# One of four weight sums of a gate/up job moved from GpSimd to VectorE

## Chip, cores and metric

The kernel runs on one core of one Trainium2 chip. The metric is the device time of one execution in microseconds, the median of several runs. The time before is 2522.84 us, the median of three runs (2516.26 to 2530.31).

## What is computed

One inference step of a small decoder trunk: two layers, each a mixer (multi-scale retention in the first, gated delta rule in the second) between two half-step SwiGLU feed-forward networks (FFNs). 512 prompt tokens and 8 sample tokens share the weights, so the kernel works on 520 columns.

```python
D_MODEL, D_FF, DEPTH = 1024, 2816, 2
def _swiglu(x, w_gu, w_down):
    a, b = jnp.split(x @ w_gu, 2, axis=-1)
    return (jax.nn.silu(a) * b) @ w_down
...
for i in range(DEPTH):
    x = x + 0.5 * _swiglu(_rmsnorm(x, norm_g[i, 0]), ffn_gu[i, 0], ffn_down[i, 0])
    hn = _rmsnorm(x, norm_g[i, 1])
...
    x = x + m
    x = x + 0.5 * _swiglu(_rmsnorm(x, norm_g[i, 2]), ffn_gu[i, 1], ffn_down[i, 1])
```

All is float32. The change touches the four FFNs alone.

## The kernel before

Every weight and activation is split into a high and a low part (float32r), and each product is made of three matmuls: high by high, high by low, low by high. ScalarE writes the high part (a copy, line 1768), VectorE the low part (raw minus high, line 2217).

An FFN is a list of 42 jobs, numbered j. A gate/up job (kind G) makes one tile of 128 hidden units: gate and up, 520 columns each. A down job (kind D) adds two output tiles of 128. Jobs 0 to 4 are gate/up; from 5 on, down and gate/up alternate until job 36; 37 is gate/up again, and 38 to 41 are down. Jobs 0 and 1 are computed whole. The other 20 gate/up jobs use a Strassen-like scheme of seven block products (numbered 1 to 7) in place of eight, for which blocks of the weights must be added up first: four sums per job, named 1, 3, 2 and 4 in the order in which GpSimd makes them (`block_sum`; lines 807, 809, 813, 817). Sums 3 and 2 are written over the raw weights, 1 and then 4 into a small tile `mixed` that two jobs use in turn. So the third sum of the order, 2, must wait until VectorE has split the raw block A, and 4 until VectorE has split what sum 1 left in `mixed`.

The blocks of a job are split in groups: A (raw blocks for products 1 and 2), 1, 2, L (two blocks for products 7 and 4) and 4 (for product 3). TensorE makes the products in the order 1, 2, 6, 5, 7, 3 (twelve matmuls each), and product 4 within the next job. Product 6 accumulates on product 1 and needs ScalarE's copy m1 of it; 7 accumulates on 6 and needs the copy u2; 3 accumulates on 5 and needs the copy m5. These copies are line 1798; SiLU is line 1802, the high part of the hidden tile line 1812. On VectorE, lines 2259, 2264 and 2269 add the products up, 2274 (2292 after a whole job) scales the gate, 2278 the SiLU, 2283, 2288 and 2297 make the hidden tile, 2302 is its low part, and 2308 adds a down job to x.

Every engine has its own queue, written out by hand as a loop over the jobs; counting semaphores tie the queues together (`blk_sum` counts GpSimd's sums, `blk_high` and `blk_low` the two parts). In GpSimd's queue, job j holds sums 2 and 4 of job j + 1 and sums 1 and 3 of job j + 2. On ScalarE and VectorE, a gate/up job that follows another one splits group 4 of its own weights; one that follows a down job has its 2, L and 4 split by VectorE at its own start, and the high parts of them by ScalarE in the down job before. SyncE's queue loads the weights of job j + 3 into the slot of job j (three slots: `raw` two, `raw_third` one) once the last group of job j, group 4, has its low part.

Of the kernel before, what the change touches and what calls it, by code (L numbers as in the profile page):

```python
# [104 lines left out]
GROUP_BLOCKS = {"A": (0, 1), "1": (2,), "2": (3,), "4": (4,)}  # L105
WHOLE = 2
WHOLE_BLOCKS = ({"A": (2, 3), "L": (6, 7)}, {"L": (0, 1), "A": (4, 5)})
SUMS = "1324"


def is_gate(j):
# [8 lines left out]
def nth(j):  # L120

    return JOBS[j][1] - WHOLE
# [228 lines left out]
def build(nc, a, outs):  # L351
    with ExitStack() as ctx:
# [53 lines left out]
        gains_turned = sem("gains_turned")  # L406
        gains_ready = sem("gains_ready")
        f_landed = [sem(f"f_landed{n}") for n in range(3)]
        blk_sum, blk_high, blk_low = sem("blk_sum"), sem("blk_high"), sem("blk_low")
        ffn_t, ffn_v, ffn_a = sem("ffn_t"), sem("ffn_v"), sem("ffn_a")  # L410
        xg_ready, xb_high, xb_low = sem("xg_ready"), sem("xb_high"), sem("xb_low")
        xt_ready, xc_high, xc_low = sem("xt_ready"), sem("xc_high"), sem("xc_low")
# [234 lines left out]
            return SPLITS_BEFORE[NJ] * f + SPLITS_BEFORE[j] + (groups_of(j).index(group) + 1 if group else len(groups_of(j)))  # L647

        def blocks_summed(f, j, n):
            return 4 * ((NG - WHOLE) * f + nth(j)) + SUMS.index(n) + 1  # L650

        def job_landed(f, j):
            return 32 * (len(range(j % 3, NJ, 3)) * f + j // 3 + 1)
# [129 lines left out]
        def _(pool):  # L783
# [14 lines left out]
            def block_sum(f, j, n):  # L798

                r_, s_ = raw_blocks(j), mixed_block(j)  # L800
                a11, a12, a21, a22 = r_[:, 0, :, 0, :], r_[:, 0, :, 1, :], r_[:, 1, :, 0, :], r_[:, 1, :, 1, :]
                tt = nc.gpsimd.tensor_tensor
                if n == "1":
                    pool.wait_ge(f_landed[j % 3], job_landed(f, j))
                    if products_before(f, j, 2):
                        pool.wait_ge(blk_low, blocks_split(*products_before(f, j, 2), "4"))
                    m_ = tt(s_, a21, a22, ALU.add)
                if n == "3":
                    m_ = tt(a21, a11, a21, ALU.subtract)
                if n == "2":  # L810
                    pool.wait_ge(blk_low, blocks_split(f, j, "A"))
                    pool.wait_ge(blk_sum, blocks_summed(f, j, "1"))
                    m_ = tt(a11, s_, a11, ALU.subtract)  # L813
                if n == "4":
                    pool.wait_ge(blk_low, blocks_split(f, j, "1"))
                    pool.wait_ge(blk_sum, blocks_summed(f, j, "2"))
                    m_ = tt(s_, a12, a11, ALU.subtract)
                m_.then_inc(blk_sum, 1)

            def before_ffn(f):  # L820
# [4 lines left out]
            def ffn(f):  # L825
                for j in range(NJ + 1):
                    nxt = after(f, j) if j < NJ else None
                    nxt2 = after(*nxt) if nxt else None
                    if nxt and is_gate(nxt[1]) and not is_whole(nxt[1]):
                        block_sum(*nxt, "2")  # L830
                        block_sum(*nxt, "4")
                    if j > LATE:
                        square_added(NORM_OUT[f], 2 * (j - LATE - 1))
                    if nxt2 and is_gate(nxt2[1]) and not is_whole(nxt2[1]):
                        block_sum(*nxt2, "1")
                        block_sum(*nxt2, "3")
                    if j > LATE:
                        square_added(NORM_OUT[f], 2 * (j - LATE - 1) + 1)
                    if f == 2 and j == LATE + 1:
                        pool.wait_ge(ffn_t, FFN_T(f"4.{GATE_AT[-1]}", f))  # L840
                        gdn_consts()
# [873 lines left out]
        def _(act):  # L1715
# [40 lines left out]
            def block_split(f, j, group):  # L1756

                if not is_gate(j) or group in "AL":
                    act.wait_ge(f_landed[j % 3], job_landed(f, j))
                if is_gate(j) and group != "A" and not is_whole(j):  # L1760
                    act.wait_ge(blk_sum, blocks_summed(f, j, {"L": "3"}.get(group, group)))
                if j == 0 and f in (1, 3):
                    act.wait_ge(parts_done, mixer_done(f, group == "L"))
                for b in blocks_of(j, group):
                    use = last_use(f, j, b)
                    if use:
                        act.wait_ge(ffn_t, FFN_T(*use))
                nc.scalar.activation(split_ends(wh, j, group), split_from(j, group), ACT.Copy).then_inc(blk_high, 1)  # L1768
# [13 lines left out]
            def ffn(f):  # L1782
# [31 lines left out]
                for j in range(NJ):  # L1814
                    p, gate_before = j - 1, is_gate(j - 1)
                    nxt = after(f, j)
                    ending, m = j > LATE, j - LATE - 1

                    def high(groups):
                        for group in groups:  # L1820
                            if nxt and group in groups_of(nxt[1]):
                                block_split(*nxt, group)

                    if is_whole(j):
                        if j:
                            silu(p)
                            h_high(p)
                        else:
                            high("L")
                        for t in MIXED_IN[f][j]:  # L1830
                            x_split(f, t)
                        if j:
                            high("A12")
                        else:
                            high("A")
                            root_of(NORM_IN[f])
                            nc.scalar.activation(table[:], eps[:], ACT.Silu)
                        continue
                    if is_gate(j):
                        if is_whole(p):  # L1840
                            block_split(f, j, "L")
                        copy(j, "m1", 1, 0)
                        if gate_before:
                            silu(p)
                            block_split(f, j, "4")
                        high("A")
                        copy(j, "u2", 6, 1)
                        if gate_before:
                            h_high(p)
                        copy(j, "m5", 5, 3)  # L1850
                        high("x12Lyz")
                        continue
                    if gate_before:
                        high("A")
                        silu(p)
                        high("1x")
                        h_high(p)
                        high("2L4yz")
                        continue
                    high("Ax")  # L1860
                    if ending:
                        tile_done(f, 2 * m)
                    high("1Ly")
                    if j == NJ - 1 and f in (0, 2):
                        first_slot(f)
                    if ending and f == 3:
                        y_copied(2 * m)
                    high("2")
                    if ending:
                        tile_done(f, 2 * m + 1)  # L1870
                    high("z")
# [301 lines left out]
        def _(dve):  # L2173
# [64 lines left out]
            def ffn(f):  # L2238
# [71 lines left out]
                for j in range(NJ + 1):  # L2310
# [4 lines left out]
                    def low(groups):  # L2315
                        for group in groups:
                            if nxt and group in groups_of(nxt[1]):
                                block_split(*nxt, group)

                    if j and not gate_before:  # L2320
                        down_added(p)
                    if is_whole(j):
                        if j:
                            whole_scaled(p)
                        else:
                            low("L")
                        todo = MIXED_IN[f][j]
                        for n, t in enumerate(todo):
                            x_mixed(f, t)
                            if n:  # L2330
                                x_split(f, todo[n - 1])
                            elif j:
                                silu_scaled(p)
                                whole_product(p)
                        if todo:
                            x_split(f, todo[-1])
                        if j:
                            h_low(p)
                            low("A12")
                        else:  # L2340
                            low("A")
                            dve.wait_ge(ssq_root, NORM_IN[f] + 1)
                            nc.vector.reciprocal(rinv[:], rinv[:]).then_inc(ssq_inv, 1)
                            dve.wait_ge(ssq_inv, NORM_IN[f] + 1)
                            mixer_stored(f)
                        continue
                    if is_gate(j):
                        if not gate_before:
                            block_split(f, j, "2")
                            block_split(f, j, "L")  # L2350
                            block_split(f, j, "4")
                        if is_whole(p):
# [14 lines left out]
                        if is_gate(j + 1):  # L2367
                            upper_second(j)
                            gate_scaled(j)
                            low("2L")  # L2370
                            continue
                        low("2y")
                        upper_second(j)
# [666 lines left out]
```

## Time and profile before

| | us |
|---|---|
| median of three runs | 2522.84 (2516.26 to 2530.31) |
| profiled execution | 2517.19 |
| its span on the core | 2515.6 |
| TensorE busy | 2454.7 |
| VectorE busy | 1789.2 |
| ScalarE busy | 1086.5 |
| GpSimd busy | 766.8 |

The profile shows one execution. Its engines are PE (TensorE matmul), PEld (TensorE weight load), DVE (VectorE), ACT (ScalarE), POOL (GpSimd) and SP (SyncE). Times in a timeline are microseconds from the span's start. A bracket behind an instruction says how long its engine was idle before it, and which instruction ended that idle time. Matmuls overlap, so 0.28 us of one matmul is its length and not its share of the time.

### The profile page before, as it was taken

What the parts mean: (1) busy time and instruction counts of PE and PEld (TensorE: products, weight loads), DVE (VectorE), ACT (ScalarE), POOL (GpSimd) and SP (SyncE); (2) the same over time, 40 slices, a digit from 0 to 9 for tenths busy, and PEclk for the clock granted to TensorE, in tenths of its full rate; (3) what the DMA queues carried; (4) which work ended last, traced back from release to release, by engine and by line L of the source; (5) the groups of instructions that cost most, each with busy time, mean ns of one, the idle gap of its engine ahead of it and who ended that gap; (6) DMA issues with size and microseconds to landing.
All of it is one profiled execution on the core that took longest, in us unless ns stands there. A gap on an engine that the chain in (4) does not pass through costs nothing.

```text
span 2515.6 us, 48517 instructions
## 1 busy us (share of the span) xinstructions
PE 2454.7 (98%) x19615; PEld 2364.2 (94%) x19615; DVE 1789.2 (71%) x2568; ACT 1086.5 (43%) x1790; POOL 766.8 (30%) x627
## 2 busy tenths in 40 slices
PE   6999999999999999999999999999999999999997
PEld 6999999898989889999999999989998998999997
DVE  7877776646464688777797777686557756977774
ACT  5444443424242454444554444453433345444443
POOL 3433321202020234333243333303520353433331
PEclk8999999999999999999999999999999999999999
DMA  4333333524252423333323333321122111233331
GB/s 120 101 102 101 101 101 131 183 99 180 98 184 85 159 76 93 101 101 101 118 77 98 99 99 108 108 85 37 52 79 80 37 51 55 84 101 101 101 94 60
DMA packets 295881, 247.96 MB, mean 99 GB/s; under 512 B 9940, under 2 KB 276364, under 8 KB 295664
## 3 DMA queue, kind: packets, MB, share of 16 engines
q1 hardware_dynamic: 281312, 197.32, 26.1%
q0 software_dynamic: 14352, 47.58, 5.4%
q8 instruction: 157, 2.57, 0.4%
q14 instruction: 60, 0.49, 0.1%
HBM read 218.81 MB, written 26.05 MB: 97 GB/s over the span
## 4 chain that ended last, share of the span: by engine, by line
PE 91%; DVE 6%; ACT 2%; issue 1%; DMA 0%; SPq 0%; POOLq 0%; ACTq 0%; POOL 0%; DVEq 0%
PE ps L1594 32%; PE ps L1615 19%; PE ps L1226 18%; PE ps L1410 5%; PE ps L1033 3%; PE ps L1651 2%; PE ps L1121 1%; PE ps L1130 1%; PE ps L1144 1%; PE ps L1354 1%; PE ps L1420 1%; PE ps L1076 1%; DVE wl L2217 1%; PE ps L1391 1%; DVE parts L2205 1%
## 5 line engine op out<-in xcount | busy, mean ns | idle before, releaser
L1594 PE MATMUL ps<-xch,wh 128*128 128x260 f32 x2240 | 634.5, 283 | 2.3 <-ACT kept L1798 1.3
L1594 PE MATMUL ps<-xch,wl 128*128 128x260 f32 x2240 | 634.5, 283 | 0.0
L1594 PE MATMUL ps<-xcl,wh 128*128 128x260 f32 x2240 | 631.5, 282 | 0.0
L1594 PEld LDWEIGHTS ps<-xch,wh 128*128 128x128 f32 x2240 | 422.6, 189 | 5.3 <-issue 2.2
L1594 PEld LDWEIGHTS ps<-xcl,wh 128*128 128x128 f32 x2240 | 421.5, 188 | 0.0
L1594 PEld LDWEIGHTS ps<-xch,wl 128*128 128x128 f32 x2240 | 420.9, 188 | 0.0
L1226 PE MATMUL ps<-xh,wh 128*128 128x260 f32 x1280 | 267.4, 290 | 1.5 <-DVE rot L2457 0.8
L2217 DVE TENSOR_TENSOR wl<-raw,wh 128x1024 fp32r<-128x1024 f32 (+1 forms) x200 | 261.7, 1332 | 9.8 <-ACT wh L1768 9.8
L1226 PE MATMUL ps<-xl,wh 128*128 128x260 f32 x1280 | 258.3, 283 | 0.0
L1226 PE MATMUL ps<-xh,wl 128*128 128x260 f32 x1280 | 258.1, 283 | 0.0
L1615 PE MATMUL ps<-hh,more_h 128*128 128x260 f32 x1152 | 231.9, 282 | 1.3 <-DVE x L2308 1.3
L1615 PE MATMUL ps<-hl,more_h 128*128 128x260 f32 x1152 | 231.7, 282 | 0.0
L1615 PE MATMUL ps<-hh,more_l 128*128 128x260 f32 x1152 | 231.4, 282 | 0.0
L1798 ACT ACTIVATE kept<-ps 128x260 f32<-128x260 f32 x240 | 92.6, 386 | 313.5 <-PE ps L1594 313.5
L1226 PEld LDWEIGHTS ps<-xh,wh 128*128 128x128 f32 x1280 | 198.4, 190 | 15.0 <-issue 10.2
L813 POOL TENSOR_TENSOR raw<-mixed,raw 128x512 f32<-128x512 f32 x56 | 75.4, 1347 | 436.2 <-DVE wl L2217 436.2
L1226 PEld LDWEIGHTS ps<-xl,wh 128*128 128x128 f32 x1280 | 199.0, 190 | 0.0
L1226 PEld LDWEIGHTS ps<-xh,wl 128*128 128x128 f32 x1280 | 198.9, 190 | 0.0
L1768 ACT ACTIVATE wh<-raw 128x1024 fp32r<-128x1024 f32 (+1 forms) x200 | 172.9, 893 | 29.3 <-POOL raw L813 24.8
L1720 ACT ACTIVATE wh<-raw 128x2048 fp32r<-128x2048 f32 x50 | 95.7, 1913 | 204.9 <-PE ps L1226 144.6
L1615 PEld LDWEIGHTS ps<-hh,more_h 128*128 128x128 f32 x1152 | 178.1, 189 | 1.6 <-DVE wl L2217 1.6
L1615 PEld LDWEIGHTS ps<-hh,more_l 128*128 128x128 f32 x1152 | 177.3, 188 | 0.0
(430 smaller groups left out, 5257.1 us busy)
## 6 DMA issues: line engine op xcount, KB each, us to landing
raw<-in_ffn_gu_dram SPq DMA_DIRECT2D x128, 512.0 KB, 5.0
raw_third<-in_ffn_gu_dram SPq DMA_DIRECT2D x48, 512.0 KB, 5.1
raw<-in_ret_w_in_dram SPq DMA_DIRECT2D x48, 512.0 KB, 4.4
raw<-in_ffn_down_dram SPq DMA_DIRECT2D x80, 256.0 KB, 2.9
s_ring<-in_state_ret_dram POOLq DMA_DIRECT2D x32, 512.0 KB, 6.4
out_dram<-s_ring POOLq DMA_DIRECT2D x32, 512.0 KB, 3.4
raw<-in_gdn_w_in_dram SPq DMA_DIRECT2D x32, 512.0 KB, 5.2
raw_third<-in_ffn_down_dram SPq DMA_DIRECT2D x48, 256.0 KB, 2.9
```

What stands on the lines that cost most here:

```text
L813: m_ = tt(a11, s_, a11, ALU.subtract)
L1033: m_ = nc.tensor.matmul(ps[:, 2 * q + h, 0:HALF], w_, v[:, kt0 + t, h * HALF:(h + 1) * HALF], start=b_, stop=e_)
L1076: m_ = nc.tensor.matmul(o, rk[:, t, jb * P:(jb + 1) * P], rq[:, t, jb * P:SEQ], start=t == 0, stop=t == 1)
L1226: m_ = nc.tensor.matmul(ps[:, 2 * q + h, 0:HALF], w_, v[:, t, h * HALF:(h + 1) * HALF], start=t == 0 and n == 0, stop=t == KT - 1 and n == 2)
L1410: m_ = nc.tensor.matmul(ps[:, bank, h * P:(h + 1) * P], left[:, h, :], right[:, h, :], start=True, stop=True)
L1594: m_ = nc.tensor.matmul(o, w_, r_, start=m in (1, 2, 5) and t == 0 and n == 0, stop=t == KP - 1 and n == 2, skip_group_check=m in (3, 4, 6 ...
L1615: m_ = nc.tensor.matmul(o[:, h, :], w_, r_[:, t, h * HALF:(h + 1) * HALF], start=b_, stop=e_)
L1651: m_ = nc.tensor.matmul(to_[:, h, :], w_, r_, start=n == 0 and i == 0, stop=n == KT - 1 and i == 2)
L1720: nc.scalar.activation(wh[:, s, :], raw[:, s, :], ACT.Copy).then_inc(w_high, 1)
L1768: nc.scalar.activation(split_ends(wh, j, group), split_from(j, group), ACT.Copy).then_inc(blk_high, 1)
L1798: nc.scalar.activation(kept[:, slot, :], ps[:, bank_of(j, m), 0:HALF], ACT.Copy).then_inc(ffn_a, FFN_A.did(f"{name}.{j}"))
L2217: nc.vector.tensor_tensor(split_ends(wl, j, group), split_from(j, group), split_ends(wh, j, group).bitcast(F32), ALU.subtract).then_inc(bl ...
```

## The change

GpSimd makes sums 1, 3 and 2 only. Sum 4 is made by VectorE in a new function `fourth_sum`, which waits for the low part of group 1 and for GpSimd's sum 2, and counts in a semaphore of its own, `blk_fourth`, on which ScalarE's high part of group 4 waits. In a gate/up job after a down job it stands between the low parts of 2 and L of the same job. Where the next job is a gate/up job, it stands at the end of the job, behind the low parts of the next job's 2 and L (in job 1, behind its 2). ScalarE's high part of group 4 of a gate/up job after a down job moves from the end of the down job into the gate/up job, behind the copy m1.

```diff
-SUMS = "1324"
+SUMS = "132"
...
-        blk_sum, blk_high, blk_low = sem("blk_sum"), sem("blk_high"), sem("blk_low")
+        blk_sum, blk_fourth, blk_high, blk_low = sem("blk_sum"), sem("blk_fourth"), sem("blk_high"), sem("blk_low")
...
         def blocks_summed(f, j, n):
-            return 4 * ((NG - WHOLE) * f + nth(j)) + SUMS.index(n) + 1
+            return (NG - WHOLE) * f + nth(j) + 1 if n == "4" else 3 * ((NG - WHOLE) * f + nth(j)) + SUMS.index(n) + 1
...
-                if n == "4":
-                    pool.wait_ge(blk_low, blocks_split(f, j, "1"))
-                    pool.wait_ge(blk_sum, blocks_summed(f, j, "2"))
-                    m_ = tt(s_, a12, a11, ALU.subtract)
...
                         block_sum(*nxt, "2")
-                        block_sum(*nxt, "4")
...
-                    act.wait_ge(blk_sum, blocks_summed(f, j, {"L": "3"}.get(group, group)))
+                    act.wait_ge(blk_fourth if group == "4" else blk_sum, blocks_summed(f, j, {"L": "3"}.get(group, group)))
...
                         if gate_before:
                             silu(p)
-                            block_split(f, j, "4")
+                        block_split(f, j, "4")
...
-                        high("2L4yz")
+                        high("2Lyz")
...
+                    def fourth_sum(c):
+                        if is_gate(c) and not is_whole(c):
+                            r_ = raw_blocks(c)
+                            dve.wait_ge(blk_low, blocks_split(f, c, "1"))
+                            dve.wait_ge(blk_sum, blocks_summed(f, c, "2"))
+                            tt(mixed_block(c), r_[:, 0, :, 1, :], r_[:, 0, :, 0, :], ALU.subtract).then_inc(blk_fourth, 1)
...
-                            low("A12")
+                            low("A1")
+                            low("2")
+                            fourth_sum(j + 1)
...
                             block_split(f, j, "2")
+                            fourth_sum(j)
                             block_split(f, j, "L")
                             block_split(f, j, "4")
...
                             low("2L")
+                            fourth_sum(j + 1)
```

## Rows read from the trace of the kernel before

**Rows 1.** The page: span, and busy time, share and instructions of each engine.

```profile
span 2515.6 us, 48517 instructions
...
PE 2454.7 (98%) x19615; PEld 2364.2 (94%) x19615; DVE 1789.2 (71%) x2568; ACT 1086.5 (43%) x1790; POOL 766.8 (30%) x627
```

**Rows 2.** Table by stretches: busy us and instructions (x) by engine, TensorE's clock, DMA.

```profile
90.00:330.00 240.00, 240.00 (x2004) 240.00 (x2004) 185.92 (x258) 106.13 (x184) 85.30 (x62) 1.00 0.35 101
```

**Rows 3.** Groups of instructions: count | busy us, mean ns | idle before, releaser.

```profile
L2217 DVE TENSOR_TENSOR wl<-mixed,wh 128x512 fp32r<-128x512 f32 x160 | 110.5, 690 | 4.9 <-ACT wh L1768 4.9
...
L817 POOL TENSOR_TENSOR mixed<-raw 128x512 f32<-128x512 f32 x56 | 72.6, 1296 | 46.2 <-DVE wl L2217 45.1
```

**Rows 4.** Timeline (start us, length us, line, operation), VectorE, one alternating pair of jobs.

```profile
235.22 3.06 DVE L2217 TENSOR_TENSOR wl<-raw,wh 128x512 fp32r<-128x512 f32 x2
238.21 0.68 DVE L2217 TENSOR_TENSOR wl<-mixed,wh 128x512 fp32r<-128x512 f32 x1
...
241.36 0.69 DVE L2217 TENSOR_TENSOR more_l<-raw,more_h 128x512 fp32r<-128x512 f32 x1 [2.13 <-ACT more_h L1768]
```

**Rows 5.** Timeline, GpSimd and ScalarE, the same pair of jobs.

```profile
234.21 1.30 POOL L807 TENSOR_TENSOR mixed<-raw_third 128x512 f32<-128x512 f32 x1 [0.80 <-DMA raw_third<-in_ffn_gu_dram]
235.46 1.75 POOL L809 TENSOR_TENSOR raw_third<-raw_third 128x512 f32<-128x512 f32 x1
...
236.11 0.39 ACT L1798 ACTIVATE kept<-ps 128x260 f32<-128x260 f32 x1 [1.02 <-PE ps L1594]
238.97 0.39 ACT L1798 ACTIVATE kept<-ps 128x260 f32<-128x260 f32 x1 [2.47 <-PE ps L1594]
```

**Rows 6.** Timeline, VectorE, jobs 2 to 4 of the second FFN.

```profile
933.83 1.29 DVE L2217 TENSOR_TENSOR wl<-raw_third,wh 128x512 fp32r<-128x512 f32 x1 [1.85 <-ACT wh L1768]
935.04 0.69 DVE L2292 TENSOR_TENSOR ps<-ps,rinv 128x520 f32<-128x520 f32 x1
935.65 1.69 DVE L2217 TENSOR_TENSOR wl<-raw_third,wh 128x1024 fp32r<-128x1024 f32 x1
...
940.22 1.22 DVE L2217 TENSOR_TENSOR wl<-raw,wh 128x1024 fp32r<-128x1024 f32 x1
...
943.89 3.54 DVE L2217 TENSOR_TENSOR wl<-raw,wh 128x512 fp32r<-128x512 f32 x2 [0.36 <-ACT wh L1768]
...
950.66 1.21 DVE L2217 TENSOR_TENSOR wl<-raw,wh 128x1024 fp32r<-128x1024 f32 x1
...
954.33 2.42 DVE L2217 TENSOR_TENSOR wl<-raw,wh 128x512 fp32r<-128x512 f32 x2 [0.36 <-ACT wh L1768]
```

**Rows 7.** Timeline, GpSimd, jobs 2 to 4 of the second FFN.

```profile
933.27 1.30 POOL L817 TENSOR_TENSOR mixed<-raw_third 128x512 f32<-128x512 f32 x1
934.52 1.73 POOL L807 TENSOR_TENSOR mixed<-raw 128x512 f32<-128x512 f32 x1
936.22 2.27 POOL L809 TENSOR_TENSOR raw<-raw 128x512 f32<-128x512 f32 x1
...
955.83 2.08 POOL L807 TENSOR_TENSOR mixed<-raw 128x512 f32<-128x512 f32 x1 [0.76 <-DMA raw<-in_ffn_gu_dram]
```

**Rows 8.** Timeline, ScalarE, jobs 2 and 3 of the second FFN.

```profile
935.77 0.59 ACT L1802 ACTIVATE ps<-ps 128x520 f32<-128x520 f32 x1 [0.75 <-DVE ps L2292]
...
937.74 0.38 ACT L1798 ACTIVATE kept<-ps 128x260 f32<-128x260 f32 x1
...
945.50 0.62 ACT L1768 ACTIVATE wh<-mixed 128x512 fp32r<-128x512 f32 x1
946.20 1.06 ACT L1768 ACTIVATE wh<-raw 128x1024 fp32r<-128x1024 f32 x1
947.62 0.39 ACT L1798 ACTIVATE kept<-ps 128x260 f32<-128x260 f32 x1 [0.35 <-PE ps L1594]
```

**Rows 9.** Chain of waits in time, jobs 2 to 4 of the second FFN.

```profile
935.22 16.73 PE ps L1594 x132
...
952.02 10.33 PE ps L1594 x84
```

## Prediction

> **What bounds the kernel now.** I read the page's busy times first: TensorE is busy for 2454.7 of 2515.6 us [rows 1]. Then the table by stretches, to see where the other 61 us lie. In the middle of a feed-forward network (FFN), where down and gate/up jobs alternate, TensorE is busy for all of 240.00 us while VectorE is busy for 185.92 and GpSimd for 85.30; 2004 matmuls in 240.00 us are 0.1198 us each, so twelve (one product of a gate/up job) take 1.44 us [rows 2]. There are four such stretches, and nothing moved between VectorE and GpSimd can make them shorter; it can only make them longer by opening a wait of TensorE. So the question is slack, and I read it from the timelines of one alternating job and of the one place where TensorE has little cover: the run of jobs 2, 3 and 4, gate/up jobs in a row at the start of each FFN. There the chain of waits shows 132 matmuls in 16.73 us, 0.9 us over 132 x 0.1198 = 15.81 [rows 9]: small waits, so some loop through ScalarE, VectorE and GpSimd already stands at the edge.
>
> **What is moved, and its price.** 80 sums (20 gate/up jobs with products, 4 FFNs) leave GpSimd, where one takes 1296 ns, and join VectorE. The nearest VectorE row is the low part of the same tile, 128x512 from SBUF and two inputs: 690 ns in the mean [rows 3], of which about 0.08 overlaps the next instruction, so 0.61 us net. Off the path it would be free both ways. It isn't alone, though: rows of the run show that such VectorE work and a GpSimd sum take turns. GpSimd's first sum starts at 934.52, while VectorE's split of group 2 runs until 935.12, and ends at 936.25, 1.73 us instead of some 1.3; VectorE's next pair of 2 and L takes 3.54 us, where 2.42 pass with less GpSimd work beside it [rows 6, 7]. The bounds of one inserted sum are therefore 0.61 us alone and 0.61 + 1.3 = 1.9 us behind a whole GpSimd sum.
> The Trainium skill, SBUF — State Buffer, section "SBUF: two separate sides", calls the pair of ports that VectorE and GpSimd share "an exclusive lock, not a bandwidth split": whoever comes first holds it for its whole instruction. The trace agrees, by the turns told above. By proportional sharing the insertion in job 2 below would cost about 1.2 instead of 1.8 us, and the sum would come out 2 to 3 us lower.
>
> **Alternating jobs (64 of the 80, and job 37 with 4).** VectorE splits groups 2 and L from 235.22 to 238.28 (3.06 us, taking turns with GpSimd's two sums of 234.21 and 235.46), then group 4 until 238.89, then idles for 2.13 us before 241.36 [rows 4, 5]. The new sum goes between 2 and L and depends on sum 2 and the low part of 1, both long done. GpSimd's sum of 235.46 already waits for its turn when 2 ends, so VectorE's sum comes behind it: it is done near 237.8, L near 238.9, group 4 near 239.5. The two GpSimd sums are held by a DMA that lands [rows 5], so without the fourth sum ahead of them they come no earlier, and VectorE wins nothing back. The idle 2.13 us cover the 0.61. ScalarE's high part of group 4 now stands behind its copy of 236.11 and waits for the sum: 237.9 to 238.5, before its next copy at 238.97 [rows 5]. TensorE asks for L with product 7, after products 1, 2, 6 and 5 of a job that starts at 234.4: at 240.15, 1.2 us after the new end. Product 3 asks for group 4 at 241.6. The refill of the slot by SyncE's queue waits for the low part of group 4, so this DMA goes out 0.6 us later, a down job's weights used a job and more after; I cost it at nothing. Sum: zero, and if the cover were gone, 0.1 us late per job would be 6.4 us. Jobs 36 and 37 have more idle than these and count zero too.
>
> **The run of jobs 2, 3, 4 (12 of the 80; the sum for job 2 is made in job 1, and so on).** Here VectorE's sum stands at the end of a job, behind groups 2 and L, and ahead of everything that the next job needs. Two things follow, worked out on the second FFN.
> Job 2. Group 2 is split until 935.12; then VectorE scales job 1's gate at 935.04, and ScalarE's SiLU follows at 935.77 [rows 6, 8]. GpSimd, rid of its fourth sum of 933.27, does sum 1 there and has sum 3 waiting when group 2 ends (as 934.52 waits now) [rows 7]. So VectorE's sum takes 1.3 + 0.6, less the overlap: 1.8 us. SiLU, the high parts of 4 and of the next A, and the copy u2 at 937.74 follow one another in ScalarE's queue without idle time, so u2 ends at 938.12 + 1.8 = 939.9. TensorE's product 7 waits for u2, and comes two products after 935.22, where product 6 of job 2 starts, at 938.1 [rows 8, 9]: no slack, 1.8 us late. About 0.2 of it goes into small gaps that TensorE has at the next two products: 1.6 late at product 1 of job 3. VectorE's split of A of job 3, now 940.22 to 941.44, moves by less, 1.1, because its L of 935.65 (1.69 us) no longer waits for GpSimd and takes 1.2.
> Job 3. **ScalarE's queue** is the point. The high part of group 4 runs at 945.50 now, as GpSimd has its sum ready; VectorE ends 2 and L only at 943.89 + 3.54 - 0.08 = 947.35 [rows 6, 8]. With 1.1 inherited and 0.6 for the sum it is ready at 949.1. Queued behind this wait are the high part of the next A (946.20, 1.06 us) and u2, now at 947.62: 949.1 + 0.6 + 1.05 + 0.4 = 951.1. Product 7 of job 3 starts two products before 935.22 + 16.73 = 951.95, at 949.05 now [rows 9], and would start at 950.65 with the 1.6. It starts at 951.2 or 951.3: 2.2 late, of which 0.1 is absorbed by the gap ahead of 952.02.
> Job 4. A of job 4 (now 950.66) comes about 1.9 later, as does what follows. Its sum meets GpSimd's sum of 955.83, which waits for a DMA that itself waits for group 4 of job 3, and so moves along [rows 6, 7]: up to 1.9 us more for VectorE, which makes the hidden layer's product late, and with it ScalarE's copy m5 that product 3 waits for. TensorE has no next A to wait for here, and a down job follows; I count 0.3.
> Together 2.1 + 0.3 = 2.4 us per FFN, and with four FFNs of the same pattern **9.6 us**. The bounds: 1.2 per FFN (4.8 in all) if VectorE's sum wins its turn in job 2 and the rest hides, 3.3 (13 in all) if all of job 4 shows.
>
> **Against the times.** The profiled execution took 2517.19 us around a span of 2515.6, and would be 2526.8. The median of the three runs is 2522.84, 0.22% higher; the difference is carried over: 2522.84 + 9.6 = 2532.4.
>
> **Rivals.**
> Only VectorE's time counts (17%): group 4 isn't waited for as I think, or the turns fall well. Then 0 to 1.2 us per FFN, at most 5: 2525. For it speaks that 0.9 us is all that shows now; against it, that ScalarE runs without idle from 935.77 to 937.74.
> Alternating jobs lose their cover (15%): one mechanism, the turns between the engines. If sum 3 of GpSimd slips behind VectorE's sum and then holds L too, L ends past 240.0, and product 7 waits. The point is 1.6 us later than now against 0.6 expected. At 0.2 us past it, 64 jobs add 13 us to the 9.6: 2545. Against it stands the DMA that fixes GpSimd's start [rows 5].
> Not slower (6%): with a sum less, GpSimd holds VectorE less, and its turns are what makes 2 and L take 3.54 us where 1.9 would do. Where the relief is more than the 0.61 inserted, the run gets shorter, and of the 0.9 us per FFN that TensorE loses there some comes back: 2 us in all, 2520. It decides by whether 2 and L become shorter by over 0.6 us in jobs 2 and 3; I think not, as sums 1 and 3 move up into the place of the fourth.
> That the change doesn't do what it says: it frees GpSimd, on which nothing in the alternating jobs waits, and delays the sum for ScalarE in the run. That is the forecast itself (62%).
>
> **How the numbers follow.** A measurement of this kernel can tell about 0.5%, or 12.6 us, from no change; its own three runs lie 14 us apart. The forecast of 9.6 lies inside that bound, yet near it: with its upper bound and the scatter of the runs about a quarter of it falls above. Slower 0.62 x 0.23 + most of 0.15 = 0.28, faster 0.02, the same 0.70. The range goes from 2519 (not slower, with scatter) to 2544 (upper bound 13 us with scatter, and the beginning of the second rival).
>
> **What would show it.** In the changed profile: 80 GpSimd sums fewer (busy time less by 104 us) and 80 VectorE instructions of 0.7 to 1.9 us; TensorE busy for all of the alternating stretches, as now; in the run, waits of TensorE for ScalarE's copies of 1.5 to 2 us in job 2 and about 0.6 in job 3, and ScalarE idle for VectorE's sum ahead of group 4 in job 3 for over 2 us. The 132 matmuls of the chain then take some 18.8 us. Waits of TensorE in the alternating stretches would make the prediction wrong upwards; a run as long as before, downwards.

## The result and the profile after

The changed kernel takes 2543.34 us (median of 6 runs, 2540.11 to 2550.19); the kernel before, run beside it, 2523.28 us. The ratio is 1.0092, 95% interval 1.007 to 1.0114: slower by 18 to 29 us, 20 by the medians, where the forecast was 9.6. The 2543.34 lies just inside the stated range, whose upper end is 2544. The profiled execution took 2543.71 us, against 2517.19 before. Its page, span and busy times (to be set beside [rows 1]):

```profile
span 2542.1 us, 48517 instructions
...
PE 2468.0 (97%) x19615; PEld 2371.1 (93%) x19615; DVE 1822.3 (72%) x2648; ACT 1092.3 (43%) x1790; POOL 657.8 (26%) x547
```

GpSimd has 80 instructions fewer and is busy for 109 us less, VectorE has 80 more and is busy for 33 us more: the change does what it says. TensorE is busy for 13 us more with the same 19615 matmuls, and its span is 26.5 us longer. The list of TensorE's waits now begins like this (engine and line that waited, what it waited for, us in total, times, longest):

```profile
PE ps L1589 <- ACT kept L1793: 9.0, 11, 1.4
PE ps L1646 <- DVE gated L2273: 8.3, 3, 6.8
PE ps L1646 <- DVE wl L2212: 7.9, 3, 2.8
PE ps L1589 <- DVE x L2303: 4.6, 22, 0.3
```

Before, the same kinds of wait were these:

```profile
PE ps L1651 <- DVE wl L2217: 9.0, 3, 4.4
PE ps L1651 <- DVE gated L2278: 7.9, 2, 7.5
...
PE ps L1594 <- ACT kept L1798: 1.3, 3, 0.6
```

The waits of line 1646 (1651 before) are at the starts of the FFNs and add to 16.9 us before and 16.2 after. Lines have moved by 5 (matmuls of a gate/up job 1594 to 1589, ScalarE's copies 1798 to 1793, the low part of the hidden tile 2302 to 2297, the addition to x 2308 to 2303); VectorE's new sum is line 2320. The waits for ScalarE's copies (9.0 us, of which 0.9 at the start of product 6 of job 2, where there were 1.3 before) are the ones I had predicted, in the runs of jobs 2 to 4. The waits of these matmuls for VectorE's addition to x are new; 22 are shown, and they lie in the alternating jobs. Their 4.6 us is not the price: where one is shown, as ahead of the matmul at 142.91 (0.15 us), the matmul before it began at 142.47, 0.44 us earlier where 0.12 is the pace, so 0.32 us is lost. The chain of waits tells how much: first the kernel before, then the kernel after, pieces of the first FFN that begin at product 1 (before) and at product 2 (after) of successive gate/up jobs.

```profile
123.82 8.62 PE ps L1594 x72
...
139.65 8.62 PE ps L1594 x72
```

```profile
126.68 7.45 PE ps L1589 x60
142.91 7.47 PE ps L1589 x60
159.10 7.43 PE ps L1589 x60
```

Before, a pair of jobs takes 15.83 us, which is 132 matmuls at full pace. After, it takes 16.2. Over the whole of the alternating stretches (from the first matmul of product 1 of job 6 to that of product 2 of job 36) the traces give 238.8 to 239.1 us before in each of the four FFNs, and 242.3, 243.0, 242.7 and 243.9 after: **16.0 us** in all. The runs of jobs 2 to 4 (from product 6 of job 2 to product 1 of job 6, by the chain) went from 34.35 to 36.16 in the second FFN, 1.8 us there and in the third and fourth, 1.6 in the first: **7.1 us**. The expectations below go by a first reading of the two, 15 and 6.6. The other 3.4 us between the two profiled executions lie at the starts of the FFNs and in the mixers, where nothing was changed, and the runs of one kernel differ by more than that.

**The runs.** VectorE and ScalarE in jobs 2 and 3 of the second FFN, answering to [rows 6, 8]:

```profile
940.99 1.11 DVE L2212 TENSOR_TENSOR wl<-raw_third,wh 128x512 fp32r<-128x512 f32 x1 [1.84 <-ACT wh L1763]
942.02 1.76 DVE L2320 TENSOR_TENSOR mixed<-raw_third 128x512 f32<-128x512 f32 x1
943.70 0.69 DVE L2287 TENSOR_TENSOR ps<-ps,rinv 128x520 f32<-128x520 f32 x1
944.31 1.21 DVE L2212 TENSOR_TENSOR wl<-raw_third,wh 128x1024 fp32r<-128x1024 f32 x1
...
952.07 3.34 DVE L2212 TENSOR_TENSOR wl<-raw,wh 128x512 fp32r<-128x512 f32 x2 [0.36 <-ACT wh L1763]
955.33 0.68 DVE L2320 TENSOR_TENSOR mixed<-raw 128x512 f32<-128x512 f32 x1
955.94 0.69 DVE L2273 TENSOR_TENSOR gated<-ps,rinv 128x520 f32<-128x520 f32 x1
```

GpSimd's sum ahead of VectorE's of job 2, and TensorE's two waits:

```profile
941.50 1.73 POOL L809 TENSOR_TENSOR raw<-raw 128x512 f32<-128x512 f32 x1
```

```profile
946.83 0.39 PE L1589 MATMUL ps<-xch,wh 128*128 128x260 f32 x1 [1.44 <-ACT kept L1793]
...
957.95 0.39 PE L1589 MATMUL ps<-xch,wh 128*128 128x260 f32 x1 [0.76 <-ACT kept L1793]
```

ScalarE:

```profile
944.43 0.59 ACT L1797 ACTIVATE ps<-ps 128x520 f32<-128x520 f32 x1 [2.26 <-DVE ps L2287]
...
946.40 0.38 ACT L1793 ACTIVATE kept<-ps 128x260 f32<-128x260 f32 x1
...
956.05 0.64 ACT L1763 ACTIVATE wh<-mixed 128x512 fp32r<-128x512 f32 x1 [2.29 <-DVE mixed L2320]
...
957.53 0.36 ACT L1793 ACTIVATE kept<-ps 128x260 f32<-128x260 f32 x1
```

VectorE's sum of job 2 (942.02) takes 1.76 us, as GpSimd's sum of 941.50 is done only at 943.23; that of job 3 takes 0.68. The copy u2 of job 2 (946.40) ends late, and ScalarE stands still for 2.29 us ahead of group 4 in job 3. TensorE waits 1.44 us and 0.76 us for the two copies (0.77 and 0.75 in the first FFN). This is the predicted mechanism.

**The alternating jobs.** Here VectorE and GpSimd around the low part of the hidden tile in one job of the first FFN. Before, VectorE and GpSimd:

```profile
138.16 0.88 DVE L2302 TENSOR_TENSOR hl<-hx,hh 128x520 fp32r<-128x520 f32 x1 [0.71 <-ACT hh L1812]
```

```profile
137.19 1.29 POOL L817 TENSOR_TENSOR mixed<-raw 128x512 f32<-128x512 f32 x1 [0.96 <-DVE wl L2217]
138.44 1.76 POOL L807 TENSOR_TENSOR mixed<-raw_third 128x512 f32<-128x512 f32 x1
```

After, VectorE and GpSimd:

```profile
139.82 1.77 DVE L2297 TENSOR_TENSOR hl<-hx,hh 128x520 fp32r<-128x520 f32 x1 [0.70 <-ACT hh L1807]
141.51 1.29 DVE L2303 SCALAR_TENSOR_TENSOR x<-ps,x 128x520 f32<-128x520 f32 x2
142.72 0.68 DVE L2212 TENSOR_TENSOR wl<-raw,wh 128x512 fp32r<-128x512 f32 x1
143.32 0.68 DVE L2320 TENSOR_TENSOR mixed<-raw 128x512 f32<-128x512 f32 x1
```

```profile
136.60 1.29 POOL L813 TENSOR_TENSOR raw<-mixed,raw 128x512 f32<-128x512 f32 x1 [10.08 <-DVE wl L2212]
139.73 1.30 POOL L807 TENSOR_TENSOR mixed<-raw_third 128x512 f32<-128x512 f32 x1 [1.84 <-DMA raw_third<-in_ffn_gu_dram]
140.99 1.76 POOL L809 TENSOR_TENSOR raw_third<-raw_third 128x512 f32<-128x512 f32 x1
```

Before, GpSimd's fourth sum (line 817) held back sum 1 (line 807), which so started 0.28 us behind the start of VectorE's low part, and the low part took 0.88 us. After, nothing stands between sum 2 (136.60) and sum 1: GpSimd is idle for 1.84 us until the weights have landed; sum 1 starts at 139.73, 0.09 us ahead of the low part, and VectorE stands until that sum is done: 1.77 us. The addition to x, next in VectorE's queue, then ends at 142.8; product 2 of the next job needs its bank, and TensorE waits. Of the 64 alternating jobs the trace has 38 with a low part of 1.56 to 1.83 us, all with sum 1 starting 0.03 to 0.30 us ahead; in the other 26 it starts behind the low part or is over by then, and the low part takes 0.70 us. Before there was none above 0.90. The loss of 16.0 us is 0.42 us for each of the 38.

### The profile page after: what moved, and what is told of

Its sections match the earlier page's. It is cut to its first block, busy times and chain, and to the rows that moved or that the text cites. A ratio compares the mean times of both kernels' runs of the same rounds, so it can differ in the third digit from the quotient of the medians.

```text
span 2542.1 us, 48517 instructions
## 1 busy us (share of the span) xinstructions
PE 2468.0 (97%) x19615; PEld 2371.1 (93%) x19615; DVE 1822.3 (72%) x2648; ACT 1092.3 (43%) x1790; POOL 657.8 (26%) x547
## 4 chain that ended last, share of the span: by engine, by line
PE 76%; DVE 16%; ACT 4%; issue 3%; POOL 1%; DMA 0%; ACTq 0%; DVEq 0%; SPq 0%; POOLq 0%
PE ps L1589 26%; PE ps L1221 19%; PE ps L1610 12%; PE ps L1405 5%; DVE wl L2212 4%; PE ps L1028 3%; DVE hl L2297 2%; DVE x L2303 2%; PE ps L1116 1%; PE ps L1139 1%; PE ps L1125 1%; DVE gated L2273 1%; DVE ps L2269 1%; ACT hh L1807 1%; DVE parts L2200 1%
## 5 line engine op out<-in xcount | busy, mean ns | idle before, releaser
L2212 DVE TENSOR_TENSOR wl<-raw,wh 128x1024 fp32r<-128x1024 f32 (+1 forms) x200 | 229.4, 1151 | 11.0 <-ACT wh L1763 11.0
```

Of the source, the lines that this page charges most:

```text
L2212: nc.vector.tensor_tensor(split_ends(wl, j, group), split_from(j, group), split_ends(wh, j, group).bitcast(F32), ALU.subtract).then_inc(bl ...
```

## Experiments

**1 and 2: one part alone.** The fourth sums are divided by job: one kernel keeps the change in the runs (jobs 2, 3, 4, 37) only, the other in the alternating jobs only. In both, GpSimd has its `n == "4"` branch back.

```diff
+def fourth_on_pool(j):
+    return not is_gate(j - 1)
...
                         block_sum(*nxt, "2")
+                        if fourth_on_pool(nxt[1]):
+                            block_sum(*nxt, "4")
...
-                        if is_gate(c) and not is_whole(c):
+                        if is_gate(c) and not is_whole(c) and not fourth_on_pool(c):
```

This is the first; the second has `return is_gate(j - 1)`, and the counts of the semaphores follow. The first also has ScalarE's high part of group 4 back at the end of the down job.

> The change in the runs of gate/up jobs alone (jobs 2, 3, 4 and 37); in the 16 alternating jobs of an FFN GpSimd makes the fourth sum and ScalarE splits group 4 in the down job, as before. Theory: the change costs two separate things, about 6.6 us in the runs of jobs 2 to 4 (ScalarE's queue behind VectorE's sum) and about 15 us in the alternating jobs (GpSimd's sum 1 now starts just ahead of VectorE's low part of the hidden tile and holds it up). So this one is at before + 6.6, near 2530 us, with TensorE's waits for ScalarE's copies of 9 us in all and no wait for VectorE's addition to x ahead of product 2. Rival (the runs are all of it, the alternating jobs lose nothing by themselves): near 2543.

> The change in the alternating jobs alone; in jobs 2, 3, 4 and 37 GpSimd makes the fourth sum as before. Theory: before + 15, near 2538 us; TensorE's runs of jobs 2 to 4 as before (132 matmuls in 16.73 us), and in about 38 of 64 alternating jobs VectorE's low part of the hidden tile takes 1.6 to 1.8 us in place of 0.83. Rival: near 2523.

Measured: the runs alone 2528.81 us, ratio 1.0034 (1.002 to 1.0047), 5 to 12 us; the alternating jobs alone 2546.27 us, ratio 1.011 (1.0081 to 1.014), 20 to 35 us. TensorE's first waits in the two:

```profile
PE ps L1604 <- ACT kept L1808: 9.1, 11, 1.4
```

```profile
PE ps L1604 <- DVE x L2318: 3.0, 14, 0.3
```

Each part brings its own wait and not the other's. In the second the run of the second FFN has its 16.75 us back, and 42 of the 64 low parts of the hidden tile are slow. The runs are as expected. The alternating part looks larger than the 15 expected, and larger than its own trace shows: its alternating stretches take 15.7 us more than those of the kernel before. The mean granted clock of TensorE, which each execution has beside its time, accounts for the difference. It was 0.981 to 0.986 in the four executions of this kernel, and 0.983 to 0.993 in the 46 executions of the kernel before that were made beside the experiments. Among those 46, 0.001 less of it goes with 2.3 us more, and a straight line leaves a scatter of 1.2 us. By this line, an estimate, the alternating part costs 15.0 us at equal clock (standard error 0.4), the runs alone 6.2 (0.3), and the whole change 23.8 (0.5), where its trace gives 16.0 + 7.1 = 23.1.

**3: sum 1 held back.** The whole change, with one wait more on GpSimd in the alternating jobs:

```diff
+                        if j > 5:
+                            pool.wait_ge(ffn_v, FFN_V(f"hl.{j - 2 if is_gate(j) else j - 1}", f))
                         block_sum(*nxt2, "1")
```

> The whole change, and GpSimd's sum 1 in the alternating jobs waits until VectorE's low part of the hidden tile is done. Theory: sum 1 that starts just ahead of that low part is the cause of the alternating jobs' loss, so it goes: about 2543 - 15 = 2528 us, low part of the hidden tile 0.7 us in every alternating job, what is left is the runs' 6.6. Rival A (VectorE simply has 0.6 us more to do in each job): 2543, as nothing of that changes. Rival B (ScalarE's high part of group 4, moved behind the copy m1 and waiting for VectorE, is what is late): 2543 too.

Measured: 2526.64 us, ratio 1.0023 (1.0 to 1.0046). VectorE has the same additional sums and ScalarE the same new order, and the alternating jobs' loss is gone: all 64 low parts take 0.70 us, and the waits of the products for the addition to x are gone; what is left is the runs' (6.4 us at equal clock, where the runs alone cost 6.2):

```profile
PE ps L1591 <- ACT kept L1795: 8.7, 11, 1.4
```

**4 and 5: GpSimd's time given back.** The whole change, and in each alternating job GpSimd subtracts ones from ones into a free tile at the place of its old fourth sum, with the same waits; its result isn't used. The first stand-in has the old sum's 512 columns, the second 640.

```diff
                         block_sum(*nxt, "2")
+                        if not is_gate(j):
+                            f_, c = nxt
+                            pool.wait_ge(blk_low, blocks_split(f_, c, "1"))
+                            pool.wait_ge(spent, spent_before(f_, c))
+                            nc.gpsimd.tensor_tensor(sq[:, 0, 0:512].rearrange("p (h n) -> p h n", h=4), every(ones[:]), every(ones[:]), ALU.subtract).then_inc(spent, 1)
```

> The whole change, and in the alternating jobs GpSimd does a subtraction of the same size in the place of its old fourth sum, from a tile of ones into a free tile: its old timing with VectorE's new work. Theory: as held, about 2528 us, since sum 1 then starts about 0.25 us behind the start of the low part of the hidden tile, not ahead of it. Rivals A and B: 2543 or more.

> As the run with a stand-in subtraction on GpSimd, whose 512 columns of ones took 1.04 us where the old fourth sum took 1.29; now 640 columns, so about 1.3 us. Theory (turns at the low part of the hidden tile): sum 1 then starts some 0.25 us behind the start of that low part instead of 0.03 ahead or behind, the 30 slow ones of 64 go to 0, TensorE's waits for the addition to x of 8.8 us go, and the time falls from 2542 to about 2527 us, although GpSimd does more. Rival (any work of GpSimd beside VectorE's sum costs): it stays at 2540 or rises.

The first missed: 2541.76 us, ratio 1.0111 (1.008 to 1.0142), hardly better than the change (21.6 us at equal clock for 23.8). Its timeline says why. GpSimd and VectorE in one job of the first FFN, then in another:

```profile
153.89 1.04 POOL L836 TENSOR_TENSOR sq<-ones 128x512 f32<-128x512 f32 x1 [0.97 <-DVE wl L2222]
154.89 1.82 POOL L808 TENSOR_TENSOR mixed<-raw 128x512 f32<-128x512 f32 x1
```

```profile
154.86 0.70 DVE L2307 TENSOR_TENSOR hl<-hx,hh 128x520 fp32r<-128x520 f32 x1 [0.70 <-ACT hh L1817]
```

```profile
185.52 1.04 POOL L836 TENSOR_TENSOR sq<-ones 128x512 f32<-128x512 f32 x1 [0.97 <-DVE wl L2222]
186.52 1.30 POOL L808 TENSOR_TENSOR mixed<-raw_third 128x512 f32<-128x512 f32 x1
```

```profile
186.54 1.83 DVE L2307 TENSOR_TENSOR hl<-hx,hh 128x520 fp32r<-128x520 f32 x1 [0.76 <-ACT hh L1817]
```

Ones against ones take 1.04 us, not 1.29, so sum 1 lands exactly on the low part of the hidden tile: 0.03 us behind it in one job, and the low part takes 0.70 us and the sum 1.82; 0.02 ahead in the other, and it is 1.83 and 1.30. 30 of 64 jobs fell on the wrong side. With 640 columns (1.25 us) none does: 2525.44 us, ratio 1.002 (0.9995 to 1.0045), and the same stretch is

```profile
154.14 1.26 POOL L836 TENSOR_TENSOR sq<-ones 128x640 f32<-128x640 f32 x1 [0.97 <-DVE wl L2222]
155.35 1.76 POOL L808 TENSOR_TENSOR mixed<-raw 128x512 f32<-128x512 f32 x1
```

```profile
155.11 0.85 DVE L2307 TENSOR_TENSOR hl<-hx,hh 128x520 fp32r<-128x520 f32 x1 [0.70 <-ACT hh L1817]
```

So 0.2 us more work on GpSimd per job makes the kernel 16 us faster by the medians, and 15 at equal clock (21.6 to 6.5). Work on GpSimd beside VectorE is not what costs, its start is.

**6 and 7: the other suspects.** The kernel before with ScalarE's group 4 moved as in the change, and the kernel before with one subtraction more on VectorE where the change puts its sum (ones from ones, result not used, 0.76 us):

```diff
                             block_split(f, j, "2")
+                            dve.wait_ge(spent, 16 * f + sum(not is_gate(c - 1) for c in GATE_AT if 0 < c < j))
+                            nc.vector.tensor_tensor(sq[:, 0, 0:512].rearrange("p (h n) -> p h n", h=4), every(ones[:]), every(ones[:]), ALU.subtract).then_inc(spent, 1)
                             block_split(f, j, "L")
```

> The kernel before, with the high part of group 4 of an alternating gate/up job moved on ScalarE from the down job to behind the copy m1; GpSimd makes all four sums. Theory: this part costs nothing (within 3 us of before), as the low part of group 4 is wanted 2 us later. Rival: it is part of the alternating jobs' loss, 5 us or more.

> The kernel before, and VectorE does one more subtraction of 128x512 (ones from ones, into a free tile) in each of the 64 alternating jobs, between the low parts of 2 and L, where the change puts its sum. GpSimd's order and times stay. Theory: VectorE's idle time of 2 us behind group 4 takes it up: within 3 us of before, low part of the hidden tile 0.83 us. Rival (VectorE's time by itself is the loss): 15 us slower.

Measured: 2520.74 us, ratio 0.9982 (0.9958 to 1.0006), and 2522.17 us, ratio 1.0006 (0.998 to 1.0032). Neither costs anything that shows; the intervals alone leave room for 1.5 and 8 us, but at equal clock the two are at -0.1 and 0.2 us, with standard errors of 0.4 and 0.3. The zero that I had given to VectorE's 0.6 us and to ScalarE's new order was right.

**8: both causes away.** The alternating part alone, with sum 1 held:

> The alternating jobs' part of the change alone, with GpSimd's sum 1 held until VectorE's low part of the hidden tile is done; jobs 2, 3, 4 and 37 as before. Theory: the two causes add up, so with both gone this is the time of before, 2520 to 2524 us, no slow low part of the hidden tile, 132 matmuls of the run in 16.7 us. Rival: something of the 15 us stays, 2530 or more.

Measured: 2519.7 us, ratio 0.9997 (0.9972 to 1.0023), no difference from before (-0.2 us at equal clock). The fourth sum can stand on VectorE in the alternating jobs at no cost and no gain, as long as GpSimd's next sum is kept where it was.

**9 and 10: inside the run.** Both on top of the third kernel. One gives job 2's fourth sum back to GpSimd (`return j == WHOLE` in `fourth_on_pool`); the other takes the copy u2 ahead in ScalarE's queue:

```diff
+                        if gate_before:
+                            copy(j, "u2", 6, 1)
                         block_split(f, j, "4")
                         high("A")
-                        copy(j, "u2", 6, 1)
+                        if not gate_before:
+                            copy(j, "u2", 6, 1)
```

> The change with sum 1 held (alternating jobs repaired), and the fourth sum of job 2 given back to GpSimd; those of 3, 4 and 37 stay on VectorE. Theory: the wait of 1.44 us for the copy u2 of job 2 goes in each FFN (it was the sum behind a whole GpSimd sum), that of 0.75 us in job 3 (ScalarE's queue behind the sum) stays or grows by a few tenths; from 935.22's counterpart to job 6 the run takes about 35.2 us where the held kernel has 36.2 and the kernel before 34.35. Rival (what matters is VectorE's load in the run as a whole): both shrink by half.

> The change with sum 1 held, and on ScalarE the copy u2 of a gate/up job that follows another goes ahead of the high parts of 4 and the next A. If ScalarE's queue ahead of u2 is all of the run's loss, the waits of 1.44 and 0.75 us go and the run is back at 34.4 us. My theory: the wait of product 7 goes but product 3 then waits for the copy m5, which stands behind the hidden tile's high part that VectorE's sum has made late; by the rows of the held kernel some 1.3 us in job 2 and 0.4 in job 3 are left, the run is at 35.5 to 36 us.

These are one execution each (2528.3 and 2526.13 us), so only their traces are read, here in the second FFN. With job 2's sum on GpSimd the run takes 34.99 us in place of 36.15: the wait of 1.44 us goes and the one in job 3 stays, 0.76 us. It is a sum behind a whole GpSimd sum that costs in job 2, and ScalarE's queue in job 3. With u2 ahead the run takes 36.00 us. TensorE in job 2 of the second FFN:

```profile
942.28 0.36 PE L1591 MATMUL ps<-xch,wh 128*128 128x260 f32 x1 [0.23 <-issue]
...
944.68 0.36 PE L1591 MATMUL ps<-xch,wh 128*128 128x260 f32 x1 [0.70 <-ACT kept L1795]
```

Ahead of product 7 of job 2 0.23 us are left, and 0.70 us of waiting have come up at product 3 for the copy m5. As expected, the loss moved to the next copy in line, since VectorE's sum makes the hidden tile late too.

## Why the prediction was wrong

The direction was right, the size was not: 9.6 us forecast, 20 measured by the medians, beyond the 12.6 that the forecast called no measurable difference. That 2543.34 still lies inside the range is owed to the second rival and to the scatter in it, not to the working.

**The step that failed** is in the alternating jobs: "The two GpSimd sums are held by a DMA that lands [rows 5], so without the fourth sum ahead of them they come no earlier". It rested on one row, the sum at 234.21 with 0.80 us of idle time for a DMA. The row of the whole group speaks against it, before and after:

```profile
L807 POOL TENSOR_TENSOR mixed<-raw 128x512 f32<-128x512 f32 x56 | 97.3, 1737 | 5.4 <-DMA raw<-in_ffn_gu_dram 5.4
```

```profile
L807 POOL TENSOR_TENSOR mixed<-raw 128x512 f32<-128x512 f32 x56 | 77.1, 1377 | 88.5 <-DMA raw<-in_ffn_gu_dram 88.5
```

Ahead of these 56 of the 80 sums GpSimd idled for 5.4 us in all before, waiting for the landing; after, for 88.5. The trace of before has such a wait in 10 of the 64 alternating jobs; in the other 54 sum 1 started at the end of the fourth sum or within 0.15 us of it, with its weights landed by then. Taking the fourth sum away moved sum 1 forward to the landing: from 0.2 to 0.3 us behind the low part's start to just ahead of it. The sum "zero" for 64 jobs was 16.0 us. I had looked for collisions at the place of the new sum, and the collision was at an instruction 3.5 us earlier that the change doesn't name.

**The second rival** (15%, alternating jobs lose their cover) had the right place and the right kind of cause, the turns between the engines, at 13 us beyond the forecast. Its own path, L late for product 7, didn't occur: the path was the low part of the hidden tile, the addition to x, and the bank of product 2. Its point of decision, 1.6 us of slack, was that of another instruction; the low part had some 0.5 us, as 0.9 us more for it made 0.4 us of waiting.

**The runs** were right in mechanism and forecast a little large: 7.1 us by the trace, 6.2 by the first experiment at equal clock, for 9.6. In job 2, product 7 was expected 1.8 us late and came 1.6 late. Job 3 was to add 0.6 and added 0.9. The small gaps that went took back 0.7 us of it, not 0.3; the 0.3 for job 4 didn't show, and the first FFN, where ScalarE before had 0.44 us of idle time ahead of u2, lost 1.6 us in place of 1.8. The chain's 132 matmuls, which I put at 18.8 us, took 18.7 (from 942.23 to product 1 of job 4 at 960.92).

**The bounds of a sum on VectorE**, 0.61 and 1.9 us, held: 0.68 us alone and 1.76 us behind a whole GpSimd sum. The case of the forecast's lower bound, in which VectorE's sum wins its turn in job 2, didn't occur in any FFN. "TensorE busy for all of the alternating stretches" was the line that showed the failed step: in the first FFN from 100 to 330 us it is busy for 229.03 of 230.00 us with 1895 matmuls, where before there were 1921.

```profile
100.00:330.00 230.00, 229.03 (x1895) 227.64 (x1894) 182.02 (x260) 100.63 (x172) 60.56 (x44) 1.00 0.36 104
```

**The Trainium skill's rule** (SBUF — State Buffer, "SBUF: two separate sides"), that whoever comes first holds the shared ports for the whole instruction, is borne out to 0.05 us by the fourth experiment. I used it for the instruction that was inserted, and not for what taking one away sets free.

## What to carry to other kernels

Where two engines take turns at something, an instruction that is taken off one of them has to be costed by what it held back: see what starts in its place, when, and which instruction of the other engine begins within a few tenths of a microsecond of that. A wait that one row shows is not the wait of the whole loop; count over all its turns what ended the idle time before the instruction, as a group's row does. And where an order works by accident of lengths, a wait of one line on a semaphore keeps it, at no cost here.

## What the runs showed of the hardware

VectorE's low part (0.70 us alone) and GpSimd's sum (1.30 us alone), starting within 0.03 us of each other, finished in whole turns: where VectorE was second it took 1.83 us, where GpSimd was second it took 1.82, and 0.05 us decided which. VectorE's addition to x, with one input in PSUM, kept its 0.65 us beside a GpSimd sum that was running (141.51 and 140.99). And GpSimd's subtraction of 128x512 took 1.04 us with one small tile of ones as both inputs, 1.29 with two different blocks of the weights (and another output tile); the cause of that stays open.
